# Halving the last expert's activation by columns, and moving one combination tile into the down product, in a one-core mixer and expert block

## The chip, the cores and the metric

The kernel runs on one core of a Trainium2 chip. The metric is the time of one execution on the device in microseconds (us); the table further down gives three executions. Five engines share the work: TensorE (PE, with its weight loads shown apart as PEld), VectorE (DVE), ScalarE (ACT), GpSimd (POOL) and SyncE (SP), which only issues transfers here.

## The reference

One decoder layer over 256 tokens of width 1024, in float32: a token mixer (attention plus a convolution), then 32 experts of which each token takes four, then a gated embedding, then a last norm. What matters here is the expert and the gated embedding behind the experts:

```python
def expert_block(args):
    xb, e = args
    g = xb @ w_gate[e] + b_gate[e]
    u = xb @ w_up[e] + b_up[e]
    g = jnp.minimum(g, SWIGLU_LIMIT)
    u = jnp.clip(u, -SWIGLU_LIMIT, SWIGLU_LIMIT)
    glu = g * jax.nn.sigmoid(SWIGLU_ALPHA * g)
    return ((u + 1.0) * glu) @ w_down[e] + b_down[e]
...
h = h + moe_ffn(rmsnorm(h, norm_ffn[i]), ...)
pg = jax.nn.sigmoid(rmsnorm(h, norm_ple[i]) @ w_ple_gate[i])
h = h + pg * (p[i] @ w_ple_proj[i])
return rmsnorm(h, norm_final)
```

## The kernel before

Every engine has its own program, written out by hand; semaphores tie them together, and the order inside an engine is the order of the code.

**The experts.** For each of the 32 experts SP streams six chunks of 2 MB: two each of the gate, the up and the down matrix, into a ring of six places. The expert works on 64 slots. TensorE makes the gate product in `bank_g` and the up product in `bank_u` (line 374), the low 512 features on partitions 0 to 63 and the high 512 on partitions 64 to 127 (a 128x64 tile of the array for each). VectorE clips the gate (L440), ScalarE takes its sigmoid (L453), VectorE multiplies (L442), clips the up product (L444) and forms the activation `h_act` (L448). TensorE turns `h_act` by four transposes (`pe_turn`, L382) into `bank_u`, ScalarE copies it to `hT` (`act_hT`, L463), TensorE makes the down product in `bank_y` from two chunks of four row blocks k each (`pe_down`, L395), and ScalarE scales it into `y_sb` (`act_y`, L468). The combination adds the expert's rows to the 256 tokens: two matmuls for each of two token tiles (`pe_combine_tile`, L405, in 64x128 tiles of the array); it reads `y_sb` and comes one expert later. For the last expert nothing is gathered for a next one, so the combination of the expert in front is split: its token tile 0, the transposes, its token tile 1, the down product, three filler matmuls (`pe_stay_warm`, L417), and the last expert's own combination.

**The tail.** SP loads `w_ple_gate` in four chunks into the ring's first places. Each chunk is split into a rounded high part (ScalarE, `gate_high`, L1261) and the rest (VectorE, `gate_low`, L152). Chunk 0 is done in two halves of 1024 columns (`gate_steps`), each counted on its own in the semaphores `pg_high` and `pg_low`; the other chunks in one piece. VectorE adds the experts' result to `h` (`add_experts`, L1681), TensorE transposes the rows (L864), VectorE scales them (`take_turned`, L1340), and they are split in the same way (`rows_high`, L1268; `rows_low`, L1688). TensorE then makes the gate product of token tile 0 block by block (`ple_gate`, L1033, six matmuls for each k of 0 to 7, with the transposes of token tile 1 in front of k = 4). Block k waits for `pg_low` at this count:

```python
pe.wait_ge(s["pg_low"], k // 2 + 2 if k else 1)
```

So k = 0 needs the first half of chunk 0, k = 1 the second half, k = 2 and 3 chunk 1, k = 4 and 5 chunk 2. Token tile 1 follows in one go, and sigmoid, sum and norm are done piece by piece until the output leaves.

Of the kernel before, what the change touches and what calls it, by code (L numbers as in the profile page):

```python
# [31 lines left out]
def build_block(nc, x, p, norm_mix, w_in, b_forget, w_attn_out, conv_w, conv_b, conv_ln_g, conv_ln_b,  # L32
# [39 lines left out]
    with ExitStack() as ctx:  # L72
# [75 lines left out]
        def gate_low(dve, c):  # L148

            for cols, count in gate_steps(c):  # L150
# [126 lines left out]
        def tap(j, m):  # L277
# [32 lines left out]
            turned hT_ready y_ready combined chunk_used  # L310
# [67 lines left out]

        def pe_turn(pe, i):
# [5 lines left out]
        def pe_down(pe, i, prepared):  # L385
            pe.wait_ge(s["hT_ready"], i + 1)
            pe.wait_ge(s["selT_ready"], prepared)
            pe.wait_ge(s["gslot_ready"], prepared)
            for c in range(PER_MAT):
                slot = 2 * PER_MAT + c  # L390
                pe.wait_ge(chunk_dma[slot], (i + 1) * 16)
                for kk in range(GROUP):
                    k = GROUP * c + kk
                    for n in range(2):
# [4 lines left out]
                last.then_inc(s["chunk_used"], 1)  # L399

# [54 lines left out]
        def act_selT(act, i, b):  # L455
            act.wait_ge(s["gathered"], i + 1)
            nc.scalar.activation(selT[:, b, :], bank_y[:, 0:P].bitcast(BF16), ACT.Copy).then_inc(s["selT_ready"], 1)  # L457
            nc.scalar.activation(gate_parts[:], bank_y[:, 256:259], ACT.Copy,
                                 accum_out=gate_slot[:, b:b + 1]).then_inc(s["gslot_ready"], 1)

# [212 lines left out]
        def _(pe):  # L673
# [327 lines left out]
            def last_one():  # L1001
# [4 lines left out]
                pe_turn(pe, i)  # L1006
                pe_combine_tile(pe, i - 1, 0, 1).then_inc(s["combined"], 1)
                pe_down(pe, i, E)
# [53 lines left out]
        def _(act):  # L1062
# [170 lines left out]
            def last_one():  # L1233
                act_sigmoid(act, E - 1)
                act_hT(act, E - 1)
# [21 lines left out]
            def gate_high(c):  # L1257
                act.wait_ge(pgate_dma[c], 16)
                act.wait_ge(s["chunk_used"], (E - 1) * RING + 2 * PER_MAT)
                for cols, _ in gate_steps(c):  # L1260
# [52 lines left out]
            def straight():  # L1313
                act_sigmoid(act, E - 1)
                act_hT(act, E - 1)
                gate_high(0)
                act_y(act, E - 1, 1)
                after_gate()
# [5 lines left out]
        def _(dve):  # L1324
# [366 lines left out]
            def tail():  # L1691
                gate_low(dve, 0)
# [3 lines left out]
                rows_low(0)  # L1696
                gate_low(dve, 1)
                rows_low(1)
# [38 lines left out]
            finish_passes(dve, further, lambda: dve_activate(dve, E - 1), tail,  # L1737
# [24 lines left out]
```

## Time and profile before

| what | value |
|---|---|
| median of three executions | 1152.45 us (1152.35 to 1152.79) |
| profiled execution, its own time | 1152.39 us |
| its span, first to last instruction | 1150.6 us |
| mean granted TensorE clock | 0.995 of full |

The span leaves out about 1.8 us of the execution's time that lies around it. Times in the trace count from the start of the span. The experts run until about 1117 us, the tail from there to the end.

### The profile page before, as it was taken

The numbers are of one execution on the slowest core, as the hardware profiler recorded it, in microseconds if no ns is written. First come the engines' busy times: TensorE is split into PE (matmuls) and PEld (weight loads), VectorE is DVE, ScalarE is ACT, GpSimd is POOL, SyncE is SP. The second block draws the span as 40 slices with busy tenths as digits, with TensorE's granted clock in tenths as the row PEclk, the third lists the DMA queues.
The fourth block names the chain that finished last, engine by engine and source line by source line (L and its number), as shares of the span: only waits on it lengthen the run. The fifth ranks groups of instructions, "written<-read, shape, count | busy, mean of one in ns | idle before, by whom it ended". The sixth has DMA issues, their size and how long they took to land.

```text
span 1150.6 us, 15944 instructions
## 1 busy us (share of the span) xinstructions
PE 1067.8 (93%) x6773; PEld 513.5 (45%) x6774; DVE 316.6 (28%) x610; ACT 192.2 (17%) x356; POOL 12.1 (1%) x35
## 2 busy tenths in 40 slices
PE   8999999999989988888999999998988888889887
PEld 6999887333333333333333333333333333333336
DVE  5989597211111111111111111111111111111137
ACT  5554243101000000000001111100000000000024
POOL 2000000000000000000000000000000000000000
PEclk9999999999999999999999999999999999999999
DMA  9845576999999999999999999999999999999980
GB/s 298 260 147 220 194 298 253 396 427 427 428 428 428 428 429 428 428 428 428 428 428 428 426 427 427 427 426 428 427 427 428 428 428 428 428 427 428 429 359 37
DMA packets 52835, 439.93 MB, mean 382 GB/s; under 512 B 5019, under 2 KB 23987, under 8 KB 27572
## 3 DMA queue, kind: packets, MB, share of 16 engines
q1 hardware_dynamic: 52500, 438.19, 91.7%
q10 hardware_dynamic: 288, 1.05, 0.2%
q8 instruction: 38, 0.62, 0.2%
q14 instruction: 9, 0.07, 0.0%
HBM read 438.17 MB, written 1.05 MB: 382 GB/s over the span
## 4 chain that ended last, share of the span: by engine, by line
PE 51%; DMA 44%; issue 2%; DVE 1%; ACT 1%; POOL 0%; POOLq 0%; DVEq 0%
DMA ring_low<-in_w_up 42%; PE bank L374 21%; PE bank L730 9%; PE bank L395 7%; PE bank L828 2%; DMA ring_low<-in_w_ple_gate 2%; PE bank L405 2%; PE bank L341 2%; PE bank L854 2%; PE bank L1033 1%; PE bank L891 1%; ACT wide L463 1%; PE bank L382 1%; PE bank L360 1%; PE bank L758 0%
## 5 line engine op out<-in xcount | busy, mean ns | idle before, releaser
L374 PE MATMUL bank<-ring_low,wide 128*64 128x512 f32 x2000 | 450.8, 597 | 46.3 <-DMA ring_low<-in_w_up 42.6
L374 PEld LDWEIGHTS bank<-ring_low,wide 128*64 128x64 f32 x2000 | 138.3, 137 | 337.3 <-issue 239.8
L395 PE MATMUL bank<-ring_high,wide 128*64 128x512 f32 x1024 | 226.8, 595 | 21.3 <-ACT wide L463 21.3
L440 DVE TENSOR_SCALAR wide<-bank 128x512 f32<-128x512 f32 x32 | 22.1, 691 | 458.8 <-PE bank L374 458.8
L395 PEld LDWEIGHTS bank<-ring_high,wide 128*64 128x64 f32 x1024 | 70.7, 137 | 155.9 <-issue 127.6
L730 PE MATMUL bank<-x_parts_r,w_parts_r 128*128 128x256 f32 x480 | 87.8, 285 | 0.0
L444 DVE TENSOR_SCALAR wide<-bank 128x512 f32<-128x512 f32 x32 | 22.1, 691 | 220.7 <-PE bank L374 220.7
L730 PEld LDWEIGHTS bank<-x_parts_r,w_parts_r 128*128 128x128 f32 x480 | 74.7, 192 | 1.5 <-issue 1.5
L457 ACT ACTIVATE wide<-bank 128x256 f32<-128x256 bf16 x32 | 12.2, 382 | 348.7 <-PE bank L351 348.7
L730 PE MATMUL bank<-x_parts_r,ring_parts 128*128 128x256 f32 x240 | 67.8, 283 | 0.0
L405 PE MATMUL bank<-wide 64*128 64x512 f32 x256 | 63.9, 616 | 0.2 <-ACT wide L468 0.2
L341 PEld LDWEIGHTS bank<-sel,wide 128*128 128x128 bf16 x1488 | 52.0, 118 | 23.6 <-issue 23.6
L453 ACT ACTIVATE wide<-wide 128x512 f32<-128x512 f32 x32 | 20.2, 630 | 241.5 <-DVE wide L440 241.5
L468 ACT ACTIVATE wide<-bank,gate_slot 128x512 f32<-128x512 f32 x32 | 22.0, 686 | 222.8 <-PE bank L395 222.8
L341 PE MATMUL bank<-sel,wide 128*128 128x64 bf16 x1488 | 55.3, 198 | 0.0
L1385 DVE SCALAR_TENSOR_TENSOR reg_d<-reg_d,params 128x256 f32<-128x256 f32 x120 | 48.8, 477 | 0.0
L730 PEld LDWEIGHTS bank<-x_parts_r,ring_parts 128*128 128x128 f32 x240 | 46.0, 192 | 0.0
L435 DVE TENSOR_TENSOR wide<-bank,params 128x512 f32<-128x512 f32 x32 | 22.1, 691 | 75.6 <-PE bank L351 75.1
L130 DVE TENSOR_TENSOR ring_parts<-ring_low,w_parts_r 128x2048 fp32r<-128x2048 f32 x17 | 38.9, 2286 | 5.4 <-ACT w_parts_r L1086 5.4
L405 PEld LDWEIGHTS bank<-wide 64*128 64x128 f32 x256 | 21.9, 186 | 40.6 <-issue 39.8
L1086 ACT ACTIVATE w_parts_r<-ring_low 128x2048 fp32r<-128x2048 f32 x17 | 32.4, 1907 | 4.9 <-DMA ring_low<-in_w_in 4.9
L442 DVE TENSOR_TENSOR wide<-wide 128x512 f32<-128x512 f32 x32 | 22.1, 692 | 22.3 <-ACT wide L453 22.3
(254 smaller groups left out, 692.8 us busy)
## 6 DMA issues: line engine op xcount, KB each, us to landing
ring_high<-in_w_down SPq DMA_DIRECT2D x64, 2048.0 KB, 21.8
ring_low<-in_w_up SPq DMA_DIRECT2D x64, 2048.0 KB, 25.6
ring_low<-in_w_gate SPq DMA_DIRECT2D x61, 2048.0 KB, 24.4
ring_low<-in_w_in SPq DMA_DIRECT2D x18, 1024.0 KB, 8.8
wide<-in_w_o SPq DMA_DIRECT2D x2, 2048.0 KB, 10.6
ring_low<-in_w_ple_gate SPq DMA_DIRECT2D x4, 1024.0 KB, 24.3
ring_low<-in_w_attn_out SPq DMA_DIRECT2D x1, 2048.0 KB, 7.7
ring_low<-in_w_conv_out SPq DMA_DIRECT2D x1, 2048.0 KB, 8.2
```

Source lines behind the costliest of these rows:

```text
L130: nc.vector.tensor_tensor(ring_parts[:, n % FRONT, :], ring_low[:, n % FRONT, :], w_parts_r[:, n % 4, :], ALU.subtract).then_inc(s["w_low" ...
L341: last = nc.tensor.matmul(bank_x[:, k * SLOTS:(k + 1) * SLOTS], x_parts[:, t, part, features(k)], sel[:, b, t, 0, :], start=n == 0, stop=n ...
L374: last = nc.tensor.matmul(dst[n * 64:(n + 1) * 64, :], xT[:, GROUP * c + kk, :], at[:, col + n * HALF:col + (n + 1) * HALF], start=False, ...
L395: last = nc.tensor.matmul(bank_y[n * 64:(n + 1) * 64, :], hT[:, k % 4, (k // 4) * 64:(k // 4 + 1) * 64], ring_slot(slot)[:, kk * D + n * H ...
L405: last = nc.tensor.matmul(acc_bank[t][n][:, :], selT[n * 64:(n + 1) * 64, b, t * P:(t + 1) * P], y_sb[n * 64:(n + 1) * 64, :], start=first ...
L435: nc.vector.tensor_tensor(xT, bank_x[:, :].rearrange("p (k s) -> p k s", k=KD), bcast(g_ffn, SLOTS), ALU.mult).then_inc(s["xT_ready"], 1)
L440: nc.vector.tensor_scalar(g_clip, bank_g[:, :], SWIGLU_LIMIT, None, ALU.min).then_inc(s["gclip_ready"], 1)
L730: last = nc.tensor.matmul(dst[:, j * BLK:(j + 1) * BLK], a, b, start=k == 0 and q == 0, stop=k == KD - 1 and q == len(products) - 1)
L828: last = nc.tensor.matmul(bank[first_bank + m // 2][:, (m % 2) * T:(m % 2 + 1) * T], out_mat(mat)[:, k, m * P:(m + 1) * P], rows[:, k, :], ...
L854: last = nc.tensor.matmul(bank[4 + 2 * t + n][:, :], merged_parts[mp][:, k, t * P:(t + 1) * P], w_o_part(wp, k)[:, n * HALF:(n + 1) * HALF ...
L1086: nc.scalar.activation(w_parts_r[:, n % 4, :], ring_low[:, n % FRONT, :], ACT.Copy).then_inc(s["w_high"], 1)
L1385: ins = nc.vector.scalar_tensor_tensor(out=conv[:, m, :], in0=z_pad[:, m, j:j + T], scalar=tap(j, m), in1=conv[:, m, :], op0=ALU.mult, op1 ...
```

## The change

On VectorE the last expert's clip of the up product and its activation are each done in two halves of the columns. Half 0 takes columns 0 and 1 of every four, half 1 columns 2 and 3; these are just the columns that transposes 0 and 1, and 2 and 3, read. On TensorE the transposes go in two pairs, each behind its half, the first pair into `bank_g`, the second into `bank_u`; ScalarE copies each pair to `hT` by itself. The down product may start after the first copy and waits for the second in front of k = 2. Token tile 1 of the combination of the expert in front, which stood between the transposes and the down product, now stands between the down product's two chunks. On ScalarE the high part of the second half of chunk 0 goes behind `act_y`, and on VectorE its low part goes behind `rows_low(0)`, with `rows_low(1)` ahead of chunk 1 where it was behind it.

```diff
+        def pe_turn_last(pe, i):
+
+            for half in range(2):
+                pe.wait_ge(s["h_ready" if half else "last_h"], i + 1 if half else 1)
+                for j in (2 * half, 2 * half + 1):
+                    last = nc.tensor.transpose((bank_g, bank_u)[half][:, j * P:(j + 1) * P], h_act[:, features(j)], ident[:])
+                last.then_inc(s["turned" if half else "last_turned"], 1)
...
+                    if by_halves and k == 2:
+                        pe.wait_ge(s["hT_ready"], i + 1)
...
                 last.then_inc(s["chunk_used"], 1)
+                if between and c == 0:
+                    between()
...
+        def dve_activate_last(dve, i):
...
+            for half in range(2):
+                cols = last_columns(half)
+                nc.vector.tensor_scalar(cols(u_clip), cols(bank_u[:, :]), SWIGLU_LIMIT, -SWIGLU_LIMIT, ALU.min,
+                                        ALU.max).then_inc(s["uclip" if half else "last_clip"], 1)
+                dve.wait_ge(s["uclip" if half else "last_clip"], i + 1 if half else 1)
+                nc.vector.scalar_tensor_tensor(out=cols(h_act), in0=cols(u_clip), scalar=1.0, in1=cols(g_clip),
+                                               op0=ALU.add, op1=ALU.mult).then_inc(s["h_ready" if half else "last_h"], 1)
+
+        def act_hT_last(act, i):
+            flat = hT.rearrange("p j s -> p (j s)")
+            for half in range(2):
+                act.wait_ge(s["turned" if half else "last_turned"], i + 1 if half else 1)
+                nc.scalar.activation(flat[:, half * 2 * P:(half + 1) * 2 * P],
+                                     (bank_g, bank_u)[half][:, half * 2 * P:(half + 1) * 2 * P],
+                                     ACT.Copy).then_inc(s["hT_ready" if half else "last_hT"], 1)
...
                 pe_combine_tile(pe, i - 1, 0, 0)
-                pe_turn(pe, i)
-                pe_combine_tile(pe, i - 1, 0, 1).then_inc(s["combined"], 1)
-                pe_down(pe, i, E)
+                pe_turn_last(pe, i)
+                pe_down(pe, i, E, True, lambda: pe_combine_tile(pe, i - 1, 0, 1).then_inc(s["combined"], 1))
                 pe_stay_warm(3)
...
             def straight():
                 act_sigmoid(act, E - 1)
-                act_hT(act, E - 1)
-                gate_high(0)
+                act_hT_last(act, E - 1)
+                gate_high(0, slice(0, 1))
                 act_y(act, E - 1, 1)
+                gate_high(0, slice(1, 2))
                 after_gate()
...
             def tail():
-                gate_low(dve, 0)
+                gate_low(dve, 0, slice(0, 1))
                 add_experts(0, "tile_combined", 1)
                 take_turned(0, g_ple, 9)
                 take_turned(1, g_ple, 10)
                 rows_low(0)
+                gate_low(dve, 0, slice(1, 2))
+                rows_low(1)
                 gate_low(dve, 1)
-                rows_low(1)
                 add_experts(1, "combined", E)
```

The first place is TensorE around the last expert's down product, before (L374 up product, L405 combination, L382 transposes, L395 down product, L417 fillers):

```order
L374 MATMUL bank<-ring_low,wide 64x512 x16
L405 MATMUL bank<-wide 128x512 x2
L382 MATMUL bank<-ident,wide 128x128 x4
L405 MATMUL bank<-wide 128x512 x2
L395 MATMUL bank<-ring_high,wide 64x512 x16
L417 MATMUL bank<-ident_b 128x512 x3
L405 MATMUL bank<-wide 128x512 x4
```

and after, where the same operations have the lines 374, 424, 394, 412 and 436:

```order
L374 MATMUL bank<-ring_low,wide 64x512 x16
L424 MATMUL bank<-wide 128x512 x2
L394 MATMUL bank<-ident,wide 128x128 x4
L412 MATMUL bank<-ring_high,wide 64x512 x8
L424 MATMUL bank<-wide 128x512 x2
L412 MATMUL bank<-ring_high,wide 64x512 x8
L436 MATMUL bank<-ident_b 128x512 x3
L424 MATMUL bank<-wide 128x512 x4
```

The two combination matmuls behind the transposes have moved between the two sets of eight of the down product.

The second place is VectorE at the start of the tail, before (L444 and L448 the last expert's clip and activation, L152 `gate_low`, L1681 `add_experts`, L1340 `take_turned`, L1688 `rows_low`):

```order
L444 TENSOR_SCALAR wide<-bank 128x512
L448 SCALAR_TENSOR_TENSOR wide<-wide 128x512
L152 TENSOR_TENSOR ring_parts<-ring_low,ring_parts 128x1024 x2
L1681 TENSOR_TENSOR h<-h,bank 128x512 x2
L1340 TENSOR_TENSOR hnT<-bank,params 128x4x128 x2
L1688 TENSOR_TENSOR x_parts_r<-hnT,x_parts_r 128x4x128
L152 TENSOR_TENSOR ring_parts<-ring_low,ring_parts 128x2048
L1688 TENSOR_TENSOR x_parts_r<-hnT,x_parts_r 128x4x128
L1681 TENSOR_TENSOR h<-h,bank 128x512 x2
L152 TENSOR_TENSOR ring_parts<-ring_low,ring_parts 128x2048 x2
```

and after (clip L490, activation L493, then L152, L1724, L1383, L1731 for the same four):

```order
L490 TENSOR_SCALAR wide<-bank 128x128x2
L493 SCALAR_TENSOR_TENSOR wide<-wide 128x128x2
L490 TENSOR_SCALAR wide<-bank 128x128x2
L493 SCALAR_TENSOR_TENSOR wide<-wide 128x128x2
L152 TENSOR_TENSOR ring_parts<-ring_low,ring_parts 128x1024
L1724 TENSOR_TENSOR h<-h,bank 128x512 x2
L1383 TENSOR_TENSOR hnT<-bank,params 128x4x128 x2
L1731 TENSOR_TENSOR x_parts_r<-hnT,x_parts_r 128x4x128
L152 TENSOR_TENSOR ring_parts<-ring_low,ring_parts 128x1024
L1731 TENSOR_TENSOR x_parts_r<-hnT,x_parts_r 128x4x128
L152 TENSOR_TENSOR ring_parts<-ring_low,ring_parts 128x2048
L1724 TENSOR_TENSOR h<-h,bank 128x512 x2
```

One 128x1024 operation of `gate_low` has moved from ahead of `add_experts` to behind `rows_low(0)`, and with it and `rows_low(1)` two operations now stand between `rows_low(0)` and the 128x2048 operation of chunk 1.

## Rows read from the trace of the kernel before

**Rows 1.** The page's busy times, and its line of DMA load in 40 slices.

```profile
PE 1067.8 (93%) x6773; PEld 513.5 (45%) x6774; DVE 316.6 (28%) x610; ACT 192.2 (17%) x356; POOL 12.1 (1%) x35
DMA  9845576999999999999999999999999999999980
```

**Rows 2.** Chain that ended last, from 1089 us on: start us, us, what.

```profile
1089.81 23.15 DMA ring_low<-in_w_ple_gate
...
1114.89 0.68 ACT wide L468
...
1115.61 1.99 PE bank L405 x8
...
1121.03 5.48 PE bank L1033 x24
```

**Rows 3.** Timeline around the last activation: start us, us, engine, line, operation, count, idle before.

```profile
1103.27 0.14 PEld L374 LDWEIGHTS bank<-ring_low,wide 128*64 128x64 f32 x2 [0.28 <-issue]
1104.22 1.13 PE L405 MATMUL bank<-wide 64*128 64x512 f32 x4
1104.34 0.69 DVE L444 TENSOR_SCALAR wide<-bank 128x512 f32<-128x512 f32 x1 [7.71 <-PE bank L374]
1105.07 0.69 DVE L448 SCALAR_TENSOR_TENSOR wide<-wide 128x512 f32<-128x512 f32 x1
1105.81 0.75 PE L382 MATMUL bank<-ident,wide 128*128 128x128 f32 x4 [0.46 <-DVE wide L448]
1106.49 1.13 PE L405 MATMUL bank<-wide 64*128 64x512 f32 x4
1106.60 0.60 ACT L463 ACTIVATE wide<-bank 128x512 f32<-128x512 f32 x1 [10.69 <-PE bank L382]
```

**Rows 4.** Timeline, from the down product to the last combination.

```profile
1107.55 7.09 PE L395 MATMUL bank<-ring_high,wide 128*64 128x512 f32 x32
1112.98 2.00 ACT L1261 ACTIVATE ring_parts<-ring_low 128x1024 fp32r<-128x1024 f32 x2 [5.78 <-DMA ring_low<-in_w_ple_gate]
1114.07 2.36 DVE L152 TENSOR_TENSOR ring_parts<-ring_low,ring_parts 128x1024 fp32r<-128x1024 f32 x2 [8.31 <-ACT ring_parts L1261]
1116.78 1.28 DVE L1681 TENSOR_TENSOR h<-h,bank 128x512 f32<-128x512 f32 x2 [0.36 <-PE bank L405]
```

**Rows 5.** Timeline, one chunk's matmuls of the up product.

```profile
1100.64 3.65 PE L374 MATMUL bank<-ring_low,wide 128*64 128x512 f32 x16 [1.24 <-DMA ring_low<-in_w_up]
```

**Rows 6.** Groups by form, 1100 to 1151 us: count, busy us, mean ns.

```profile
L1714 DVE TENSOR_TENSOR reg_e<-reg_e,reg_b 128x256 f32<-128x256 f32 x2 | 0.8, 425 | 1.4 <-ACT reg_e L1275 1.4
L152 DVE TENSOR_TENSOR ring_parts<-ring_low,ring_parts 128x1024 fp32r<-128x1024 f32 x2 | 2.4, 1222 | 8.3 <-ACT ring_parts L1261 8.3
```

**Rows 7.** Timeline of VectorE, 1119 to 1127 us.

```profile
1119.69 0.69 DVE L1688 TENSOR_TENSOR x_parts_r<-hnT,x_parts_r 128x512 fp32r<-128x512 f32 x1
1120.31 2.28 DVE L152 TENSOR_TENSOR ring_parts<-ring_low,ring_parts 128x2048 fp32r<-128x2048 f32 x1
1122.51 0.68 DVE L1688 TENSOR_TENSOR x_parts_r<-hnT,x_parts_r 128x512 fp32r<-128x512 f32 x1
1123.11 1.28 DVE L1681 TENSOR_TENSOR h<-h,bank 128x512 f32<-128x512 f32 x2
1124.31 4.48 DVE L152 TENSOR_TENSOR ring_parts<-ring_low,ring_parts 128x2048 fp32r<-128x2048 f32 x2
```

**Rows 8.** Timeline of TensorE's weight loads and matmuls in the gate product.

```profile
1120.65 5.42 PEld L1033 LDWEIGHTS bank<-ring_parts,x_parts_r 128*128 128x128 f32 x24
...
1127.21 16.92 PE L1033 MATMUL bank<-ring_parts,x_parts_r 128*128 128x512 f32 x96
1144.17 0.47 ACT L1275 ACTIVATE reg_e<-bank,stat 128x256 f32<-128x256 f32 x1 [0.92 <-PE bank L1033]
```

**Rows 9.** Busy by stretch: us, PE, PEld, DVE, ACT, POOL, clock, DMA, GB/s.

```profile
1090.00:1100.00 10.00, 7.53 (x34) 2.23 (x34) 1.39 (x2) 0.63 (x1) 0.00 (x0) 1.00 1.01 429
1144.00:1151.00 7.00, 0.13 (x2) 0.00 (x0) 1.98 (x5) 1.70 (x4) 0.54 (x1) 0.69 0.20 75
```

More of the change, by code:

```diff
@@ L146, in gate_steps, with gate_low @@
             return [(slice(0, D), 1), (slice(D, 2 * D), 2)]
-        def gate_low(dve, c):
-            for cols, count in gate_steps(c):
+        def gate_low(dve, c, steps=slice(None)):
+            for cols, count in gate_steps(c)[steps]:
                 dve.wait_ge(s["pg_high"], count)
@@ L309, in build_block @@
             sel_ready gathered xT_ready gslot_ready selT_ready gclip_ready gsig_ready gglu uclip h_ready
-            turned hT_ready y_ready combined chunk_used
+            turned hT_ready y_ready combined chunk_used last_clip last_h last_turned last_hT
             tile_combined tail_h tail_pg tail_sig tail_step tail_row tail_sq tail_gain tail_mean out_ready last_ready""".split()
@@ L377, in pe_expand, with last_columns @@
                 last.then_inc(s["chunk_used"], 1)
+        def last_columns(half):
+            return lambda x_: x_.rearrange("p (q r) -> p q r", r=GROUP)[:, :, 2 * half:2 * half + 2]
         def pe_turn(pe, i):
@@ L383, in pe_turn, with pe_down @@
             last.then_inc(s["turned"], 1)
-        def pe_down(pe, i, prepared):
-            pe.wait_ge(s["hT_ready"], i + 1)
+        def pe_turn_last(pe, i):
[4 more added lines that the diff above has]
+                last.then_inc(s["turned" if half else "last_turned"], 1)
+        def pe_down(pe, i, prepared, by_halves=False, between=None):
+            if by_halves:
+                pe.wait_ge(s["last_hT"], 1)
+            else:
+                pe.wait_ge(s["hT_ready"], i + 1)
             pe.wait_ge(s["selT_ready"], prepared)
@@ L393, in pe_down @@
                     k = GROUP * c + kk
+                    if by_halves and k == 2:
+                        pe.wait_ge(s["hT_ready"], i + 1)
                     for n in range(2):
@@ L1254, in further, with gate_high @@
                 act_y(act, i, 0)
-            def gate_high(c):
+            def gate_high(c, steps=slice(None)):
                 act.wait_ge(pgate_dma[c], 16)
                 act.wait_ge(s["chunk_used"], (E - 1) * RING + 2 * PER_MAT)
-                for cols, _ in gate_steps(c):
+                for cols, _ in gate_steps(c)[steps]:
                     nc.scalar.activation(gate_part(c, 0)[:, cols], ring_low[:, c, cols],
@@ L1735, in tail @@
                                                     None, ALU.mult).then_inc(s["out_ready"], 1)
-            finish_passes(dve, further, lambda: dve_activate(dve, E - 1), tail,
+            finish_passes(dve, further, lambda: dve_activate_last(dve, E - 1), tail,
                           lambda: dve.wait_ge(s["combined"], E * CHUNKS), late=one)
```

8 lines of the change are left out of this document (7 added, 1 removed).

## The prediction

> **What bounds the kernel now.** I read the page first. TensorE is busy 93% of the span and the DMA engines 90% or more in nearly every slice while the experts run; the load falls away in the last two of 40 slices [rows 1]. The change touches only the last 46 us, so it can be judged from the point where the weights stop being the limit. The chain of waits gives that point: 23.15 us of it are the transfer of the first chunk of `w_ple_gate`, landing at 1112.96; from there it goes through ScalarE's `act_y` at 1114.89 to the combination at 1115.61 and on TensorE to the gate product [rows 2]. Chunks land in the order of issue, so the last down chunk, 1 MB of gate weights ahead at 429 GB/s, is there by about 1110.5 [rows 2, 9].
>
> Then I read the timeline around the last activation [rows 3], on to the combination [rows 4], then VectorE's queue in the tail [rows 7] against TensorE's there [rows 8]. From 1127.21 TensorE runs its last 96 matmuls without a gap to 1144.13, and ScalarE picks the last piece up at 1144.17 [rows 8]. Whatever delays TensorE in the tail thus delays the end one for one.
>
> **The change, part by part.**
>
> *The halves.* A clip and an activation of 512 columns take 0.69 us each, one behind the other with 0.04 between [rows 3]. The trace has no operation on pairs out of every four columns. Its nearest row is the 128x256 operation at 0.43 [rows 6]; the upper bound is the full 512-column time, 0.69, since the stride spans those 512 columns. I take 0.43: the number of elements is the same. Two operations with no wait between them overlap a little (two of 0.68 take 1.28 [rows 4], so 0.07 to 0.08). Clip 0 runs 1104.34 to 1104.77, activation 0 1104.81 to 1105.24, clip 1 1105.17 to 1105.60, activation 1 1105.64 to 1106.07. TensorE starts 0.05 after VectorE's end (1105.76 to 1105.81 [rows 3]), so the second pair of transposes starts at 1106.12 and not all four at 1105.81.
>
> Here a rule of the Trainium skill bears on the price. In Vector Engine (DVE) Microarchitecture Reference, section 5.2, a stream keeps its full rate as long as it comes in runs of two adjacent 4-byte words that start on an 8-byte boundary, whatever the hop between runs; single words with hops cost up to about 1.7 times as much per column. The halves are just such pairs, and by this rule the price is the row's 0.43. No row of before shows the pattern, so the bound of 0.69 stays.
>
> *The start of the down product.* Four transposes take 0.75 from first to modelled end [rows 3], with 0.14 from one to the next (0.56 of weight loads by four), so two take 0.47. The first pair may start once token tile 0 of the combination has left the array: 1104.22 + 1.13 less 0.07, about 1105.28, which is also when its half is ready. Its copy then ends by 1106.25 even at the 512-column copy's rate (0.60 less a third). The 0.07 is a regular thing: where the tile shape changes, the next weight load comes 0.07 before the modelled end of the last matmul (1106.49 + 1.13 = 1107.62, and the down product starts at 1107.55 [rows 3, 4]; up product 1100.64 + 3.65 = 1104.29, combination 1104.22 [rows 3, 5]). So the down product may start at 1106.12 + 0.47 - 0.07 = 1106.52, against 1107.55: 1.03 us earlier. The second copy is ready about 0.5 later and is needed 1.7 later, for k = 2; it hides.
>
> *Token tile 1 between the chunks.* Before, it filled the time of ScalarE's copy: the copy ended at 1107.20 [rows 3], the down product could have begun at about 1107.24, so the tile cost 0.31. Now nothing covers it. Down chunk 0 is 16 matmuls, 3.65 to its modelled end (the same shape in [rows 5]); the combination's tile is another shape, so it starts at 3.58, takes 1.13 less 0.07, and chunk 1 starts at 4.64 and ends at 8.29. Undivided it is 7.09 [rows 4]. The insertion costs 1.20. The end of the down product: 1106.52 + 8.29 = 1114.81, against 1107.55 + 7.09 = 1114.64. So the 1.03 gained is more than given back. Last down chunk: landed by 1110.5, needed at 1111.16, no wait.
>
> *ScalarE's order.* Before, `act_y` started at 1114.89, 0.25 after the product's end, because the second half of chunk 0's high part was in front of it (the pair runs 1112.98 to 1114.98 [rows 4]). Now only the first half is in front, ended by about 1114.0. `act_y` starts 0.04 behind the product, at 1114.85: 0.04 us earlier. The two effects cancel. The combination, `add_experts`, the transposes and `rows_low(0)` follow 0.04 earlier. The moved high half (1.05) and chunk 1's high part end at about 1118.4, before the first rows are turned at about 1119.
>
> *VectorE's order in the tail.* This is where it costs. Before, the second half of the low part (1.22, or 1.14 from start to start: 2.36 less 1.22 [rows 4, 6]) ran while VectorE would have waited anyway: it idled another 0.36 before `add_experts` [rows 4]. Now it stands behind `rows_low(0)`, where the queue has no gap. Block k = 2 needs chunk 1's low part. Start-to-start times from [rows 7]: `rows_low(0)` 0.62, moved half 1.14, `rows_low(1)` 0.60, then chunk 1 for 2.28: 4.64 from 1119.65, so ready at 1124.29, and TensorE goes on at 1124.34. Before it was ready at 1122.59, 1.74 less moved work in front of it.
>
> TensorE's k = 0 starts at 1120.65 behind ten fillers, its 24 matmuls at 5.48 / 24 = 0.228 apiece [rows 2, 8]: k = 1 at 1122.0 (moved half ready about 1121.5, no wait), k = 2 at 1120.65 + 12 x 0.228 = 1123.39 before. It had 0.8 to spare; now it waits until 1124.34. Everything on TensorE behind it is 0.95 later. The next waits hold: chunk 2's low part ends at about 1127.7 for a k = 4 now at 1128.15; chunk 3's at 1129.9 for k = 6 at 1130.9; the rows of token tile 1 come about 1.1 later, at 1132.5, and are needed at 1133.6.
>
> *Sum.* -0.04 at the combination, +0.99 by VectorE's queue: +0.95. The profiled execution took 1152.39 for its span of 1150.6, and the median is 1152.45, so nothing shifts between them: 1152.45 + 0.95 = 1153.4 us, 0.08% slower. Changes under 0.2% (2.3 us) are about what a measurement of this kernel cannot tell from none.
>
> **The rivals.**
>
> 1. *As forecast*: TensorE waits about 1 us in front of k = 2, and the down product ends where it did. 1153.4; own range 1152.9 to 1153.9. Chance 0.73.
>
> 2. *Not slower: the combination comes early enough to pay for the wait.* If passing to the other tile shape costs less between chunks than in [rows 3], or the pairs overlap more, `act_y` comes earlier, and all of VectorE's queue with it. But `act_y` can't go before the first high half ends, about 1114.0 (1112.98 and 1.0), 0.9 earlier than before: the transfer bounds it. At that bound the sum is +0.99 - 0.9 = +0.1, 1152.5. It decides only if the product ends before about 1114.1, which needs 0.7 less than computed. Even with the tile at its pace alone (0.86 for 1.20) the sum is +0.6. Chance 0.10 for anything from 1152.3 to 1152.9.
>
> 3. *Strided halves run at the full-row time* of 0.69. Clip 1 then ends at 1106.38, activation 1 at 1107.11, the down product starts at 1107.56 and ends at 1115.85; `act_y` is 1.0 later, the sum +2.0: 1154.4. For it: no row. Against it: equal element counts. Chance 0.10 for anything from 1153.9 to 1154.6. By the rule on pairs of the Trainium skill (Vector Engine (DVE) Microarchitecture Reference, section 5.2) it would not happen at all.
>
> 4. *Slower beyond doubt: the new wait lowers TensorE's clock.* At 1.2 instead of 2.4 GHz, 12 matmuls of 2.7 us take 5.4, so +2.7 on top: 1156.1; it decides if the lower level holds for about 1.4 us of such work. For it: in the last 7 us, where TensorE does nothing, the mean clock is 0.69 [rows 9]. Against it: the experts have waits of 1.2 us for weights, with the clock at 1.00 throughout [rows 5, 9], and this wait is shorter. Chance 0.04.
>
> 5. *The change doesn't do what it says.* The wait in front of k = 2 vanishes, because TensorE reaches that block late for a reason of its own. Nothing speaks for it: both start from the same combination. Chance 0.03, at 1152.4.
>
> **How the numbers follow.** The predicted time is the first case's. The range goes from the not-slower cases to the slow-stride bound, 1152.4 to 1154.3; outside are the clock and the ends of the others, about one in ten. Faster by over 0.2% needs 2.3 us, more than the whole span from the transfer to the combination holds (1112.96 to 1115.61 is 2.65, of which `act_y` and a high half take 1.7): 0.02. Slower by over 0.2%: the clock case, 0.04. Within: 0.94.
>
> **What would show it.** In the profile after: down product's first weight load near 1106.5; token tile 1 near 1110.1 and chunk 1 near 1111.2; `act_y` within 0.1 of 1114.85; clips and activations of the halves at 0.43; `act_y` no longer behind a high half; VectorE without idle time between `rows_low(0)` and `add_experts(1)`; chunk 1's low part ending near 1124.3; TensorE idle about 1 us in front of the thirteenth gate matmul; last matmul at about 1145.1. The forecast is wrong if the product's end moves by more than 0.5, if that wait isn't there, or if a second one follows at k = 4, which has 0.45 to spare.

## The result: 0.13% slower, and the profile after

The changed kernel takes 1153.69 us (median of 22 executions, 1152.34 to 1154.37) against 1152.28 us before (22 executions, 1150.60 to 1153.11). The ratio is 1.0013, 95% interval 1.0007 to 1.0019, so it is slower by 0.8 to 2.2 us. The profiled execution took 1153.51 us for a span of 1151.4 us, against 1152.39 and 1150.6.

These two pairs already differ in a second place: 2.1 us of the execution lie outside the span after the change, and 1.8 before. The span of every execution is on record, not only that of the profiled one. After the change the difference of time and span is 2.07 to 2.18 us in all 22 executions (mean 2.13). For the kernel before, in the executions timed beside the experiments, it is 1.72 to 1.85 (mean 1.78). So 0.35 us of what was lost is in no row of the traces.

The 22 executions before lie up to 2.5 us apart, more than the effect. So each run below is also judged by a **stretch** of its trace that holds all that was changed: from the start of the last up chunk's 16 matmuls to ScalarE's start on the last piece of the gate. Before it is 1144.17 - 1100.64 = 43.53 us [rows 5, 8].

The page of the kernel after says little of the change: VectorE has 612 instructions and ScalarE 357, three more together, and every share of busy time is as before [rows 1]. The timeline around the last activation does; it answers to [rows 3] (start us, us, engine, line, operation, count, idle time before it). The last up chunk starts 0.14 earlier than in the trace of before, so 0.14 is added wherever a time is set beside one of before or a forecast.

```profile
1100.50 3.65 PE L374 MATMUL bank<-ring_low,wide 128*64 128x512 f32 x16 [1.24 <-DMA ring_low<-in_w_up]
...
1104.20 0.42 DVE L490 TENSOR_SCALAR wide<-bank 128x256 f32<-128x256 f32 x1 [7.71 <-PE bank L374]
1104.66 0.43 DVE L493 SCALAR_TENSOR_TENSOR wide<-wide 128x256 f32<-128x256 f32 x1
...
1105.93 0.51 PE L394 MATMUL bank<-ident,wide 128*128 128x128 f32 x2 [0.29 <-DVE wide L493]
...
1106.37 3.65 PE L412 MATMUL bank<-ring_high,wide 128*64 128x512 f32 x16
...
1109.96 1.13 PE L424 MATMUL bank<-wide 64*128 64x512 f32 x4
...
1111.02 3.65 PE L412 MATMUL bank<-ring_high,wide 128*64 128x512 f32 x16
```

The half operations take 0.42 to 0.43 us each. The second pair of transposes starts at 1105.93, the down product at 1106.37 (with 0.14 added 1106.51, where before had 1107.55). The tile of the combination stands at 1109.96, and the second chunk only at 1111.02, 4.65 after the first. On to the combination, as in [rows 4]:

```profile
1112.86 1.06 ACT L1303 ACTIVATE ring_parts<-ring_low 128x1024 fp32r<-128x1024 f32 x1 [5.99 <-DMA ring_low<-in_w_ple_gate]
...
1114.72 0.69 ACT L511 ACTIVATE wide<-bank,gate_slot 128x512 f32<-128x512 f32 x1 [0.81 <-PE bank L412]
...
1116.64 1.28 DVE L1724 TENSOR_TENSOR h<-h,bank 128x512 f32<-128x512 f32 x2 [1.47 <-PE bank L424]
```

`act_y` (L511) waits for TensorE, no longer for a high half, and starts at 1114.86 in the time of before, against 1114.89. VectorE now idles 1.47 us ahead of `add_experts` (L1724) where it idled 0.36. What it doesn't do there it does later; this answers to [rows 7, 8], with weight loads of the gate product (L1075) among VectorE's rows and the last piece (L1317):

```profile
1119.55 0.69 DVE L1731 TENSOR_TENSOR x_parts_r<-hnT,x_parts_r 128x512 fp32r<-128x512 f32 x1
...
1120.16 1.22 DVE L152 TENSOR_TENSOR ring_parts<-ring_low,ring_parts 128x1024 fp32r<-128x1024 f32 x1
1120.50 2.71 PEld L1075 LDWEIGHTS bank<-ring_parts,x_parts_r 128*128 128x128 f32 x12
...
1121.29 0.69 DVE L1731 TENSOR_TENSOR x_parts_r<-hnT,x_parts_r 128x512 fp32r<-128x512 f32 x1
...
1121.90 2.29 DVE L152 TENSOR_TENSOR ring_parts<-ring_low,ring_parts 128x2048 fp32r<-128x2048 f32 x1
...
1124.23 2.61 PEld L1075 LDWEIGHTS bank<-ring_parts,x_parts_r 128*128 128x128 f32 x12 [1.02 <-DVE ring_parts L152]
...
1127.98 16.92 PE L1075 MATMUL bank<-ring_parts,x_parts_r 128*128 128x512 f32 x96
```

```profile
1144.94 0.47 ACT L1317 ACTIVATE reg_e<-bank,stat 128x256 f32<-128x256 f32 x1 [0.83 <-PE bank L1075]
```

In these rows VectorE has no idle time from 1119.55 on. TensorE's weight loads stop after twelve, for 1.02 us, until VectorE's low part of chunk 1 (L152, 128x2048) ends at 1124.19. The last 96 matmuls take 16.92 us without a gap, as before [rows 8], but start 0.91 later. The stretch is 1144.94 - 1100.50 = 44.44 us: 0.91 longer. The busy times by stretch (us, PE, PEld, DVE, ACT, POOL, clock, DMA, GB/s) show the granted clock through that wait:

```profile
1120.00:1124.00 4.00, 3.63 (x17) 2.45 (x14) 4.00 (x4) 4.00 (x5) 0.00 (x0) 1.00 0.03 12
```

It stays at 1.00, the 2.4 GHz level.

### The profile page after: what moved, and what is told of

The parts are those of the page before. It is cut to its first block, busy times and chain, and to the rows that moved or that the text cites. A ratio compares the mean times of both kernels' runs of the same rounds, so it can differ in the third digit from the quotient of the medians.

```text
span 1151.4 us, 15948 instructions
## 1 busy us (share of the span) xinstructions
PE 1068.6 (93%) x6773; PEld 513.5 (45%) x6774; DVE 316.9 (28%) x612; ACT 192.5 (17%) x357; POOL 12.2 (1%) x35
## 3 DMA queue, kind: packets, MB, share of 16 engines
q10 hardware_dynamic: 288, 1.05, 0.3%
HBM read 438.17 MB, written 1.05 MB: 381 GB/s over the span
## 4 chain that ended last, share of the span: by engine, by line
PE 50%; DMA 45%; DVE 2%; issue 1%; ACT 1%; POOL 0%; POOLq 0%; DVEq 0%; ACTq 0%
DMA ring_low<-in_w_up 44%; PE bank L374 21%; PE bank L773 9%; PE bank L412 7%; PE bank L871 2%; PE bank L424 2%; PE bank L897 2%; PE bank L341 2%; DVE ring_parts L152 1%; PE bank L934 1%; ACT wide L506 1%; PE bank L386 1%; PE bank L360 1%; PE bank L801 0%; PE bank L828 0%
## 5 line engine op out<-in xcount | busy, mean ns | idle before, releaser
L374 PE MATMUL bank<-ring_low,wide 128*64 128x512 f32 x2000 | 451.0, 597 | 46.0 <-DMA ring_low<-in_w_up 41.8
L374 PEld LDWEIGHTS bank<-ring_low,wide 128*64 128x64 f32 x2000 | 138.3, 137 | 337.4 <-issue 240.8
L511 ACT ACTIVATE wide<-bank,gate_slot 128x512 f32<-128x512 f32 x32 | 22.0, 688 | 223.6 <-PE bank L412 223.6
L360 PE MATMUL bank<-reg_a,hot 96*64 96x512 bf16 x128 | 25.0, 384 | 2.8 <-issue 2.8
```

Of the source, the lines that this page charges most:

```text
L360: nc.tensor.matmul(dst[n * 64:(n + 1) * 64, :], hot[:, b, :], bias3[:, which * D + n * HALF:which * D + (n + 1) * HALF], start=True, stop= ...
L374: last = nc.tensor.matmul(dst[n * 64:(n + 1) * 64, :], xT[:, GROUP * c + kk, :], at[:, col + n * HALF:col + (n + 1) * HALF], start=False, ...
```

## The experiments

The theory: the loss is VectorE's new order in the tail, which makes TensorE wait for a low part; the halves gain about a microsecond at the start of the down product, and the tile between its chunks gives more than that back. The first rival: the tile, with its changes of the array's tile shape, is itself the loss. The second: the wait in front of k = 2 isn't what ends last.

| run | what differs | stretch, us | time outside the span, mean us | ratio to before (95% interval) |
|---|---|---|---|---|
| before | | 43.53 | 1.78 | |
| after | the change | 44.44 | 2.13 | 1.0013 (1.0007 to 1.0019) |
| e1 | before, with the tail's new order alone | 44.28 | 1.79 | 1.0004 (0.9995 to 1.0013) |
| e2 | halves and tile, old tail | 43.75 | 2.15 | 0.9999 (0.9990 to 1.0008) |
| e3 | halves alone | 43.55 | 2.14 | 0.9999 (0.9990 to 1.0009) |
| e4 | after, low weights last for k = 0 to 3 | 44.09 | 2.13 | 1.0006 (0.9997 to 1.0015) |
| e5 | after, tile behind the down product | 43.69 | 2.14 | 1.0006 (0.9997 to 1.0015) |
| e6 | e5 and a new order of the gate product | 42.78 | 2.13 | 1.0000 (0.9991 to 1.0009) |
| e7 | e6 without the halves | 43.04 | 1.78 | 0.9998 (0.9989 to 1.0007) |
| e10 | e6 with early squares | 41.91 | 2.14 | 0.9991 (0.9982 to 1.0000) |
| e11 | before with e10's tail | 42.46 | 1.77 | 0.9988 (0.9979 to 0.9997) |

The stretch is from one trace each. The timed ratios have intervals of about 1 us to each side, so of the steps between these runs only those of the stretch are resolved.

The fourth column falls into two groups that don't overlap in any execution: 2.07 to 2.22 us for every run with the divided activation, 1.72 to 1.85 for every run without it. e3 has the halves and neither the moved tile nor the new tail, and is in the upper group; e1 and e7 are made from the changed kernel, with its four added semaphores, and call the undivided activation; they are in the lower one. So the 0.35 us come with the divided activation. What in it takes that time outside the span no run shows.

### e1: the tail's order alone

```diff
-                pe_turn_last(pe, i)
-                pe_down(pe, i, E, True, lambda: pe_combine_tile(pe, i - 1, 0, 1).then_inc(s["combined"], 1))
+                pe_turn(pe, i)
+                pe_combine_tile(pe, i - 1, 0, 1).then_inc(s["combined"], 1)
+                pe_down(pe, i, E)
...
-            finish_passes(dve, further, lambda: dve_activate_last(dve, E - 1), tail,
+            finish_passes(dve, further, lambda: dve_activate(dve, E - 1), tail,
```

(against the changed kernel, with `act_hT` for `act_hT_last` too)

> The kernel before with only the reordered tail: ScalarE's second high half of chunk 0 behind act_y, VectorE's second low half behind rows_low(0), rows_low(1) ahead of chunk 1. Activation, transposes and down product as before. Measure: from the start of the last up chunk's 16 matmuls to ScalarE's start on the last piece of the gate, 43.53 us before and 44.44 us after. Theory (the loss is VectorE's new order): act_y starts 0.2 us earlier, TensorE waits about 1.2 us in front of k = 2, the stretch is 44.3 us. Rival (the loss is the tile of the combination between the chunks, with its two changes of tile shape): the stretch is 43.5 or less.

Timeline of this run: last up chunk, `act_y`, second half of the gate product's loads, last piece.

```profile
1100.87 3.65 PE L374 MATMUL bank<-ring_low,wide 128*64 128x512 f32 x16 [1.23 <-DMA ring_low<-in_w_up]
...
1114.91 0.69 ACT L511 ACTIVATE wide<-bank,gate_slot 128x512 f32<-128x512 f32 x1 [0.73 <-PE bank L412]
...
1124.42 2.63 PEld L1076 LDWEIGHTS bank<-ring_parts,x_parts_r 128*128 128x128 f32 x12 [1.03 <-DVE ring_parts L152]
...
1145.15 0.47 ACT L1318 ACTIVATE reg_e<-bank,stat 128x256 f32<-128x256 f32 x1 [0.87 <-PE bank L1076]
```

The stretch is 44.28. `act_y` comes at 14.04 in the stretch against 14.25 before, the wait in front of k = 2 is there in full (1.03, where I had put down about 1.2), and with the halves and the tile gone most of the loss remains: 0.75 of 0.91. The first rival falls for this part. The time of whole executions does not resolve it: the interval of e1's ratio contains 1.

### e2: halves and tile, with the old tail

```diff
-                gate_low(dve, 0, slice(0, 1))
+                gate_low(dve, 0)
...
-                gate_low(dve, 0, slice(1, 2))
-                rows_low(1)
                 gate_low(dve, 1)
+                rows_low(1)
...
-                gate_high(0, slice(0, 1))
+                gate_high(0)
                 act_y(act, E - 1, 1)
-                gate_high(0, slice(1, 2))
```

> The changed kernel with the tail's order as before: halves of columns and the tile between the two down chunks alone. Theory: the down product starts 1.03 us earlier and ends 0.17 us later, act_y starts where it did because the second high half holds it anyway, and the stretch is 43.5 us (43.53 before, 44.44 after). Rival (the changes of tile shape cause the loss): 44.0 us or more.

```profile
1101.06 3.65 PE L374 MATMUL bank<-ring_low,wide 128*64 128x512 f32 x16 [1.24 <-DMA ring_low<-in_w_up]
...
1111.58 3.65 PE L412 MATMUL bank<-ring_high,wide 128*64 128x512 f32 x16
...
1113.61 2.00 ACT L1303 ACTIVATE ring_parts<-ring_low 128x1024 fp32r<-128x1024 f32 x2 [6.19 <-DMA ring_low<-in_w_ple_gate]
...
1115.52 0.67 ACT L511 ACTIVATE wide<-bank,gate_slot 128x512 f32<-128x512 f32 x1
...
1144.81 0.47 ACT L1317 ACTIVATE reg_e<-bank,stat 128x256 f32<-128x256 f32 x1 [0.92 <-PE bank L1075]
```

The second chunk starts at 1111.58 and takes 3.65, so the product ends at 14.17 in the stretch, against 1114.64 - 1100.64 = 14.00 before: 0.17 later, the size expected. The stretch is 43.75, 0.22 over before and over the expectation. The trace says where that is from: the first high half starts at 12.55 in the stretch, where before had 12.34 [rows 4], since the gate weights landed that much later, and `act_y` starts 1.91 behind it in both. With the old tail it's the transfer that `act_y` follows, not the product. So this run shows the product's end, but not a price of the tile by itself.

### e3: halves alone

```diff
-                pe_down(pe, i, E, True, lambda: pe_combine_tile(pe, i - 1, 0, 1).then_inc(s["combined"], 1))
+                pe_combine_tile(pe, i - 1, 0, 1).then_inc(s["combined"], 1)
+                pe_down(pe, i, E, True)
```

(and the old tail, as in e2)

> Halves of columns alone: token tile 1 of the combination stands behind the transposes and ahead of the down product as before, tail as before. Theory: transposes end 0.03 us or so earlier or later than before plus the tile's 1.06 us, so the down product starts at the old time within 0.1 us and the stretch is 43.5 us: without the tile moved the halves bring nothing. Rival (the halves are a gain that the tile's move eats): the down product starts 0.5 us or more earlier, stretch 43.0.

```profile
1099.14 3.65 PE L374 MATMUL bank<-ring_low,wide 128*64 128x512 f32 x16 [1.25 <-DMA ring_low<-in_w_up]
...
1106.07 7.09 PE L412 MATMUL bank<-ring_high,wide 128*64 128x512 f32 x32
...
1142.69 0.47 ACT L1318 ACTIVATE reg_e<-bank,stat 128x256 f32<-128x256 f32 x1 [0.92 <-PE bank L1076]
```

The down product starts at 6.93 in the stretch; before it was 1107.55 - 1100.64 = 6.91. Stretch 43.55. The first pair of transposes is early, but the second starts later than all four did, and the tile behind them starts when the second pair is done. The theory holds: by themselves the halves bring nothing here.

### e8 and e9: what a change of tile shape costs

```diff
+                if tiny and c == 0:
+                    nc.tensor.matmul(bank_x[0:64, 0:64], ident_b[:, 0:64], ident_b[:, 0:64], start=True, stop=True)
```

(e8; in e9 the weights are `ident_b[:, 0:128]` and the output `bank_x[:, 0:64]`. Base is the kernel before, last expert only.)

> The kernel before, with one tiny matmul (bfloat16, 64 columns wide, in the down product's 128x64 tile shape) between the two chunks of the last down product; its result is not used. Theory (only a change of tile shape makes the array run dry): it costs under 0.1 us, the down product's first to last weight load stays 6.06 us within 0.1. Rival (any matmul put between costs the same as a shape change): 0.3 us or more, as in e9.

> As e8, with the tiny matmul in a 128x128 tile. Theory: the array runs dry ahead of it and behind it; the down product's first to last weight load grows by 0.3 to 0.6 us over e8. Rival: no difference from e8.

Weight loads, of e8 the first and last of the down product and the first behind it, of e9 the same and the tiny matmul's:

```profile
1108.33 0.20 PEld L395 LDWEIGHTS bank<-ring_high,wide 128*64 128x64 f32 x4 [0.76 <-ACT wide L465]
...
1114.40 0.19 PEld L395 LDWEIGHTS bank<-ring_high,wide 128*64 128x64 f32 x2 [0.24 <-issue]
...
1115.40 0.33 PEld L419 LDWEIGHTS bank<-ident_b 128*128 128x128 bf16 x3 [0.81 <-issue]
```

```profile
1107.28 0.20 PEld L395 LDWEIGHTS bank<-ring_high,wide 128*64 128x64 f32 x4 [0.76 <-ACT wide L465]
...
1110.86 0.10 PEld L401 LDWEIGHTS bank<-ident_b 128*128 128x128 bf16 x1 [0.81 <-issue]
...
1113.63 0.14 PEld L395 LDWEIGHTS bank<-ring_high,wide 128*64 128x64 f32 x2 [0.28 <-issue]
...
1114.58 0.33 PEld L419 LDWEIGHTS bank<-ident_b 128*128 128x128 bf16 x3 [0.81 <-issue]
```

From the first weight load to the last, e8 takes 1114.40 - 1108.33 = 6.07 us and e9 1113.63 - 1107.28 = 6.35. Before, the last was at 6.06. The first load behind the product comes at 7.07 in e8 and 7.30 in e9, and came at 7.01 before. So the tiny matmul costs 0.01 to 0.06 in the product's own tile shape and 0.28 to 0.29 in another. The difference, 0.23 to 0.28, is a little less than the 0.3 to 0.6 that I had put down. In e9 its weight load comes 0.81 after the load ahead of it has ended, where the pairs of loads of the product are 0.28 apart. The rival (any matmul costs the same) falls. Each of the two runs is one execution. The Trainium skill has this in TensorEngine Tiling (Array Packing), Key Properties: a change of tiling mode drains the engine; the trace agrees, with the 0.28 us beside it. The changed kernel's product takes 1111.02 + 3.65 - 1106.37 = 8.30 and not 7.09: 0.86 of the 1.21 is the tile's own two matmuls at their pace, and the remaining 0.35 is about what e9 shows.

### e4: the low weights later

```diff
+                for k in range(4):
+                    pe.wait_ge(s["pg_high"], (1, 2, 3, 3)[k])
+                    for piece in pieces[:2]:
+                        ple_gate(piece, k, (0, 2))
+                for k in range(4):
+                    pe.wait_ge(s["pg_low"], (1, 2, 3, 3)[k])
+                    for piece in pieces[:2]:
+                        ple_gate(piece, k, (1,))
```

> The changed kernel, with the gate product of k = 0 to 3 of token tile 0 in another order: for each k first the products that need only the high weights, and the products with the low weights of all four k behind them. The sum is the same, in another order. Theory: chunk 1's low part is needed 2.3 us later, the wait of about 1 us in front of k = 2 is gone, and the stretch is 43.5 us against 44.44. Rival (the wait is not what ends last): the stretch stays within 0.2 us of 44.44.

```profile
1100.43 3.65 PE L374 MATMUL bank<-ring_low,wide 128*64 128x512 f32 x16 [1.24 <-DMA ring_low<-in_w_up]
...
1120.44 5.43 PEld L1075 LDWEIGHTS bank<-ring_parts,x_parts_r 128*128 128x128 f32 x24
...
1127.56 1.91 PEld L1075 LDWEIGHTS bank<-ring_parts,x_parts_r 128*128 128x128 f32 x9 [0.50 <-DVE ring_parts L152]
...
1144.52 0.47 ACT L1325 ACTIVATE reg_e<-bank,stat 128x256 f32<-128x256 f32 x1 [0.48 <-PE bank L1075]
```

The wait in front of k = 2 is gone: 24 weight loads in one go. The stretch is 44.09, so 0.35 came back and not 0.94. A plain miss, though more came back than the 0.2 that the rival allowed: the loads behind the transposes now wait 0.50 for VectorE in front of k = 4. VectorE's whole queue is 1.1 later than before, and k = 4 had only 1127.21 - 1126.59 = 0.62 to spare in the trace of before. In the changed kernel that wait was hidden, since TensorE had already stood still at k = 2.

### e5: the tile behind the product

```diff
-                pe_down(pe, i, E, True, lambda: pe_combine_tile(pe, i - 1, 0, 1).then_inc(s["combined"], 1))
-                pe_stay_warm(3)
-                pe_combine_tile(pe, i, b, 0).then_inc(s["tile_combined"], 1)
-                pe_combine_tile(pe, i, b, 1).then_inc(s["combined"], 1)
+                pe_down(pe, i, E, True)
+                pe_combine_tile(pe, i - 1, 0, 1).then_inc(s["combined"], 1)
+                pe_combine_tile(pe, i, b, 0, last_y=True).then_inc(s["tile_combined"], 1)
+                pe_combine_tile(pe, i, b, 1, last_y=True).then_inc(s["combined"], 1)
```

(with `last_y`, `act_y` and the combination use `g_sig`'s place for y)

> The changed kernel with token tile 1 of the combination behind the down product, in place of the three fillers, and the last expert's y in a buffer of its own so that act_y needn't wait for that tile. Theory (the tile with its two changes of shape costs 1.2 us between the chunks, and covers part of the wait for the last down chunk): the down product starts where it did, waits up to 0.5 us for that chunk, ends 0.7 us earlier, act_y starts 0.6 to 0.8 us earlier, the wait in front of k = 2 stays about 1 us, and the stretch from the last up chunk to the last gate piece is 43.7 us against 44.44. Rival (the last down chunk sets the end of the product either way): less than 0.3 us earlier, stretch 44.1 to 44.4.

```profile
1099.29 3.65 PE L374 MATMUL bank<-ring_low,wide 128*64 128x512 f32 x16 [1.25 <-DMA ring_low<-in_w_up]
...
1105.16 3.65 PE L412 MATMUL bank<-ring_high,wide 128*64 128x512 f32 x16
...
1109.07 3.65 PE L412 MATMUL bank<-ring_high,wide 128*64 128x512 f32 x16 [0.26 <-DMA ring_high<-in_w_down]
...
1112.77 0.69 ACT L511 ACTIVATE wide<-bank,gate_slot 128x512 f32<-128x512 f32 x1 [0.15 <-PE bank L412]
...
1122.29 2.59 PEld L1075 LDWEIGHTS bank<-ring_parts,x_parts_r 128*128 128x128 f32 x12 [1.02 <-DVE ring_parts L152]
...
1142.98 0.47 ACT L1317 ACTIVATE reg_e<-bank,stat 128x256 f32<-128x256 f32 x1 [0.81 <-PE bank L1075]
```

The product takes 1109.07 + 3.65 - 1105.16 = 7.56 us, where it takes 7.09 undivided and without a wait, so it loses 0.47 at the transfer of the second chunk (0.26 of it shows as idle time of the modelled matmuls): between the chunks the tile had covered a wait for weights. That transfer is there at 1109.07 - 1099.29 = 9.78 in the stretch, which is 1110.42 in the time of before; the prediction had 1110.5. `act_y` is at 1112.77 - 1099.29 = 13.48 in the stretch, 0.74 earlier than after the change (14.22); the wait in front of k = 2 is 1.02 again, and the stretch is 43.69, as expected to 0.01. So of the price of 1.21 for the tile between the chunks about 0.75 could be had back.

### e6 and e7: the gate product asks for the low parts last

```diff
+                part(two, lo, ALL, high=True, x_high=3)
+                part(two, lo, LOWX, x_low=3)
+                part(two, lo, LOWW, low=True)
+                part(two, hi, ALL, high=True, x_high=4)
+                part(two, hi, LOWX, x_low=4)
+                turn_tail(1)
+                part(two, hi, LOWW, low=True, done=True)
```

(`lo` is k = 0 to 3, `hi` k = 4 to 7; `ALL` is high rows with high weights, `LOWX` low rows, `LOWW` low weights. Token tile 1's pieces go likewise, and `pe_stay_warm(10)` is `pe_stay_warm(5)`.)

> As e5_tile_behind, and the gate product in an order that asks for VectorE's low parts last: for four k at a time first high rows with high weights, then low rows, then low weights; token tile 1's transposes ahead of the last low weights of token tile 0; five fillers in place of ten. The sum is the same, in another order. Theory (VectorE's queue is what TensorE waits for): the gate product starts 1.5 to 1.9 us earlier than before the change, no wait above 0.3 us, stretch 41.7 to 42.1 us against 43.53 before and 44.44 changed, so 0.13 to 0.16% faster than before. Rival (the low parts end as late as they did and the waits only move behind): stretch 43 or more.

```profile
1099.79 3.65 PE L374 MATMUL bank<-ring_low,wide 128*64 128x512 f32 x16 [1.24 <-DMA ring_low<-in_w_up]
...
1118.13 9.52 PE L1075 MATMUL bank<-ring_parts,x_parts_r 128*128 128x512 f32 x40
...
1128.35 13.29 PE L1075 MATMUL bank<-ring_parts,x_parts_r 128*128 128x512 f32 x80
...
1131.72 1.27 ACT L1334 ACTIVATE reg_e<-bank,stat 128x512 f32<-128x512 f32 x2 [0.47 <-POOL stat L682]
...
1142.57 0.46 ACT L1334 ACTIVATE reg_e<-bank,stat 128x256 f32<-128x256 f32 x1
```

TensorE did what was expected: it starts at 18.34 in the stretch (before 20.01) and its last matmul ends at 1128.35 + 13.29 - 1099.79 = 41.85, 1.64 earlier than before (43.49). But the stretch is 42.78 and the number is missed. ScalarE's first piece (L1334 at 1131.72) waits 0.47 for GpSimd's power (L682) of a mean square that stands behind the second token tile's split on VectorE, and from there the pieces follow one another between ScalarE and VectorE, down to the last at 1142.57, which starts with no idle time ahead of it: ScalarE is still at the square of the piece before. The bound had gone from TensorE to that chain. The time was missed too: 0.13 to 0.16% faster was expected, and the ratio is 1.0000 (0.9991 to 1.0009). The 0.75 that the stretch gained is set against 0.35 more outside the span.

> As e6_all_orders with the last expert's activation, transposes and copy undivided as before the change. Theory: the down product starts at 1107.24 in the time of before and not at 1106.5, but the last down chunk lands at about 1110.5, so the product ends only 0.2 to 0.4 us later than with the halves: stretch 42.0 to 42.4. Rival (the halves are worth what they bring to the start, 0.7 us): stretch 42.6 or more.

```profile
1100.53 3.65 PE L374 MATMUL bank<-ring_low,wide 128*64 128x512 f32 x16 [1.24 <-DMA ring_low<-in_w_up]
...
1107.14 7.09 PE L412 MATMUL bank<-ring_high,wide 128*64 128x512 f32 x32 [0.69 <-ACT wide L506]
```

The edit puts `pe_turn`, `act_hT` and `dve_activate` back. Its down product starts at 1107.14 - 1100.53 = 6.61 in the stretch (e6: 1105.66 - 1099.79 = 5.87), its `act_y` at 13.74 (e6: 13.50), and its stretch is 43.04, 0.26 over e6. The numbers expected were too low by what e6's were, but the difference of the two, which was the question, is in the 0.2 to 0.4 expected: of the halves' 0.74 at the start of the product the last weights' transfer takes two thirds back. Of whole executions not even the rest is left: e6 has 2.13 us outside the span and e7 1.78, so what the halves gain in the stretch, 0.26, is less than the 0.35 they lose outside it.

### e10 and e11: squares early, and the same tail on the kernel before

```diff
                 gate_high(3)
-                rows_high(2)
-                rows_high(3)
                 act.wait_ge(s["tail_h"], 4)
                 square(1, tok_tmp[:, 1, :])
+                rows_high(2)
+                rows_high(3)
...
+                for t in range(NT):
+                    mean_square(t, t + 1, 2 * NT + t + 2)
                 take_turned(2, g_ple, 11)
                 take_turned(3, g_ple, 12)
                 rows_low(2)
                 rows_low(3)
-                for t in range(NT):
-                    mean_square(t, t + 1, 2 * NT + t + 2)
```

> As e6_all_orders, with the second token tile's square on ScalarE and both mean squares on VectorE ahead of that tile's split, so that the first sigmoid no longer waits for GpSimd's power. In e6 TensorE ended at 41.85 us of the stretch but ScalarE took the last piece at 42.78, because the pieces ahead of it started late (the first at a wait for GpSimd). Theory: that start was the new bound; now the last piece follows TensorE and the stretch is 41.9 us (43.53 before, 44.44 changed), 0.14% faster than before. Rival (the work per piece on VectorE and ScalarE is the bound by itself): 42.5 or more.

> The kernel before, with only the gate product's order, five fillers in place of ten and the early squares of e10; last expert, combination and chunk 0's parts as before. Theory (the tail could start on the high rows 1 us sooner, whatever the last expert does): gate product starts 0.9 to 1.0 us earlier, stretch 42.5 to 42.7 us. Rival (the gain of e6 and e10 comes from the tile's place and the halves): stretch 43.2 or more.

Of e10, then of e11: last up chunk, of e11 the gate product too, and the last piece.

```profile
1100.73 3.65 PE L374 MATMUL bank<-ring_low,wide 128*64 128x512 f32 x16 [1.25 <-DMA ring_low<-in_w_up]
...
1142.64 0.47 ACT L1334 ACTIVATE reg_e<-bank,stat 128x256 f32<-128x256 f32 x1 [0.47 <-PE bank L1075]
```

```profile
1099.94 3.65 PE L374 MATMUL bank<-ring_low,wide 128*64 128x512 f32 x16 [1.24 <-DMA ring_low<-in_w_up]
...
1119.01 9.36 PE L1033 MATMUL bank<-ring_parts,x_parts_r 128*128 128x512 f32 x40
...
1142.40 0.47 ACT L1292 ACTIVATE reg_e<-bank,stat 128x256 f32<-128x256 f32 x1 [0.46 <-PE bank L1033]
```

e10's last piece waits for TensorE again (0.47 us of idle time with L1075 as the releaser), and its stretch is 41.91, on the number. e11 starts its gate product at 19.07 in the stretch, 0.94 before that of the kernel before, and comes to 42.46, 1.07 less than before. By time, e10 is 1150.84 us and e11 1150.24 us against 1152.01 of before in the same runs: ratios 0.9991 (0.9982 to 1.0000) and 0.9988 (0.9979 to 0.9997). Both beat the changed kernel; e11 is faster than the kernel before beyond its interval, e10 just at the edge of it. Which of the two is faster is not settled: the stretch gives e10 0.55 us, of which 0.37 are lost again outside the span (2.14 against 1.77), and its median is the longer one.

## Why the prediction was right

**What bounds.** TensorE's last 96 matmuls run without a gap before and after, and a delay ahead of them reached the end of the span: 0.91 at k = 4 (1127.98 and 0.14 against 1127.21) and 0.91 at the last piece.

**Halves.** 0.43 was taken for each and 0.42 to 0.43 measured; the bound of 0.69 wasn't touched. The Trainium skill's rule on runs of two adjacent words (Vector Engine (DVE) Microarchitecture Reference, section 5.2) holds in this trace. The page states it for the SBUF; the activation's operands lie there, while the clip reads a PSUM bank, and both took the same. Where the prediction gives single words with hops "up to about 1.7 times" the cost, the page's table has 1.71 to 1.76 ns per column against 1.05 for hops over regions on the sources or the output alone, and up to 2.51 for small steps; no run here has such a pattern, and nothing in the sum rests on it. Two transposes take 0.51 from first to modelled end, not 0.47, and the second pair starts at 1106.07, not 1106.12. These two misses cancel, so part of the next agreement is luck.

**Start and end of the down product.** Forecast 1106.52, measured 1106.51; tile at 1110.10, measured 1110.10; second chunk 1111.16 and 1111.16. The insertion cost 1.21 where 1.20 was given, and e9 shows the part of it that is a change of shape.

**`act_y`.** Forecast 1114.85, measured 1114.86. That it was free of the second high half mattered in e1, where it came 0.21 earlier; in e2 it was held by it.

**VectorE's order.** Low part of chunk 1 forecast for 1124.29, measured 1124.33; TensorE on at 1124.34 and 1124.37. e1 shows that this order alone gives 0.75 of the loss; by the forecast's own terms it should give 0.99 less the 0.21 of `act_y`, 0.78.

**The sum.** +0.95 forecast, +0.91 in the stretch, and +0.8 to +2.2 by the interval of the timed runs, whose middle, 0.13%, is above the 0.08% forecast. One term is missing from the forecast. It added what it read in the trace to the median, as if the 1.8 us outside the span would stay; they became 2.13. With that term the sum is 0.91 + 0.35 = 1.26 us, and the medians differ by 1.41; the 0.15 left are well inside the interval. So the mechanism in the span was forecast rightly, and the median fell into the range in spite of a term that was put at nothing. The prediction was too cautious on one point: 0.08% was to be hidden in the measurement, but 22 executions of each kernel told the change from none.

**The rivals.** An early combination did not come: `act_y` moved by 0.03. Slow strides: refuted. A lower clock: refuted, 1.00 through the wait. No wait at k = 2: refuted. The slack at k = 4 was forecast at 0.45, with TensorE already moved back by the wait at k = 2, and is about 0.4. It is there only because of that first wait; the expectation of e4 left this out, and e4 missed by it.

## What to carry to other kernels

Work that is moved out of an engine's idle time has to go somewhere, and where its queue has no gap every later product is late by its full length; look up who waits for those. Between two matmul groups of another tile shape, a small insertion cost its own pace and about 0.3 us more here. When a wait is removed, work out the next one's slack as if the first had never been there (e4), and after that who follows the engine that was freed (e6). And set the time of whole executions beside the span: a gain of 0.26 us in the trace (e6 against e7) was smaller than what the same edit cost outside it.

## What was not expected

The landing of the tail's first weights, counted from the start of the last up chunk, differs between runs: ScalarE's first high half starts at 12.34 us before, 12.36 after, 12.55 in e2, 12.25 in e8, 12.74 in e9 and 12.80 in e4, and from 12.24 to 12.80 over all thirteen traces. Where both high halves stand in front of `act_y`, the combination moves with it, by up to 0.5 us (e8 against e9): half of what this change lost in the stretch. No edit touches these transfers; why their landing differs isn't shown.
